# Mixture layer 3: gate and up of every unit in one block of four column groups

## What was changed

In layer 3, every unit's gate and up now run in one block: for each of eight steps of the contraction, gate and up of both experts, in four column groups of one bank (bank 0 for even units, bank 1 for odd). The block waits for both pairs, and the semaphore that frees their slots (`chunk_done`) is raised at its last step. ScalarE and VectorE read their halves of that bank. The loads of the last unit's gate and up are issued by halves in turn (gate, up, gate, up), and TensorE starts on the first halves; the last down pair's first two quarters are issued when TensorE has done those, the other two when it is done with the gate pair. The order of the pairs and the six slots stay.

```diff
@@ -713,14 +713,14 @@
                             sp.dma_start(slot(n)[:, cols], expert_source(L, kind, 2 * u + c)[:, cols]
                                          ).then_inc(pair_part_loaded if q < 3 else slot_loaded[n % NSLOT], 16)
 
-                def load_last_up(j):
+                def load_last_gate_and_up():
                     for h in range(2):
-                        for c in range(2):
-                            n = chunk_no(L, j + c, True)
-                            cols = slice(h * (SLOT // 2), (h + 1) * (SLOT // 2))
+                        cols = slice(h * (SLOT // 2), (h + 1) * (SLOT // 2))
+                        for kind, c in itertools.product(("gate", "up"), range(2)):
+                            n = chunk_no(L, first_chunk(units, kind, units - 1) + c, True)
                             if h == 0:
                                 sp.wait_ge(chunk_done, (G - 1) * per_group + (n - NSLOT + 1))
-                            sp.dma_start(slot(n)[:, cols], expert_source(L, "up", G * 2 * units - 2 + c)[:, cols]
+                            sp.dma_start(slot(n)[:, cols], expert_source(L, kind, G * 2 * units - 2 + c)[:, cols]
                                          ).then_inc(slot_loaded[n % NSLOT] if h else pair_part_loaded, 16)
 
                 def load_extra(c, parts):
@@ -807,15 +807,17 @@
                     sp.wait_ge(early_psum, 2 * L + 1)
                 if L == 2:
                     for j in range(per_group - 2):
-                        if j == first_chunk(units, "up", units - 1):
-                            load_last_up(j)
-                        elif 2 * (j // 2) not in EXTRA_AT and j != first_chunk(units, "up", units - 1) + 1:
+                        if j == first_chunk(units, "gate", units - 1):
+                            load_last_gate_and_up()
+                        elif 2 * (j // 2) not in EXTRA_AT and expert_order(units)[j // 2] not in (("gate", units - 1), ("up", units - 1)):
                             load_unit_chunk(G - 1, j, True, 2 * D if j // 2 == first_chunk(units, "down", SLICE_UNIT) // 2 else 0)
                     for f in range(4):
                         for c in range(2):
                             n = chunk_no(L, per_group - 2 + c, True)
                             cols = slice(f * D, (f + 1) * D)
                             if f == 0:
+                                sp.wait_ge(quarter_free, 4)
+                            elif f == 2:
                                 sp.wait_ge(chunk_done, (G - 1) * per_group + (n - NSLOT + 1))
                             sp.dma_start(slot(n)[:, cols], expert_source(L, "down", G * 2 * units - 2 + c)[:, cols]).then_inc(last_quarter[f], 16)
 
@@ -1455,48 +1457,52 @@
 
                     def hidden(kind, u):
 
-                        outside = extra and (kind, u) == ("gate", 0)
-                        in_halves = extra and (kind, u) == ("up", units - 1)
-                        if in_halves:
-                            pe.wait_ge(pair_part_loaded, 16 * 8)
-                            w = [slot(chunk_no(L, first_chunk(units, kind, u) + c, last)) for c in range(2)]
-                        elif outside:
-                            pe.wait_ge(extra_loaded[0], 16 * sum(len(parts) for parts in EXTRA_PARTS[0:2]))
-                        else:
-                            w = load(kind, u)
+                        w = load(kind, u)
                         b = BANK[0 if kind == "gate" else 1]
                         per_chunk = CH // F
                         for e in range(per_chunk):
                             for kt in range(KT):
                                 if (kind, u, e) == ("gate", 0, 0):
                                     rows_copied(kt)
-                                if in_halves and kt == KT // 2:
-                                    load(kind, u)
-                                if first and (kind, u) == ("gate", 1) and kt % 2 == 0:
-                                    pe.wait_ge((xc_act, xc_dve)[kt // 2 % 2], gather0 // 2 + kt // 4 + 1)
                                 for c in range(2):
                                     q = (u * per_chunk + e) * 2 + c
                                     col = e * KT * F + kt * F
                                     i = mm(b[n_slots * c:n_slots * (c + 1), e * F:(e + 1) * F], x[:, kt, q * n_slots:(q + 1) * n_slots],
-                                           extra_weights(c, kt) if outside else w[c][:, col:col + F], start=kt == 0, stop=kt == KT - 1)
-                                    if outside and kt == KT - 1 and c:
-                                        i.then_inc(extra_psum, 1)
-                                    elif e == per_chunk - 1 and kt == KT - 1 and not outside:
+                                           w[c][:, col:col + F], start=kt == 0, stop=kt == KT - 1)
+                                    if e == per_chunk - 1 and kt == KT - 1:
                                         i.then_inc(chunk_done, 1)
 
                     def gate_and_up(u):
 
-                        w = {kind: load(kind, u) for kind in ("gate", "up")}
+                        outside = extra and u == 0
+                        in_halves = extra and u == units - 1
+                        if outside:
+                            pe.wait_ge(extra_loaded[0], 16 * sum(len(parts) for parts in EXTRA_PARTS[0:2]))
+                        elif not in_halves:
+                            gate = load("gate", u)
+                        if in_halves:
+                            pe.wait_ge(pair_part_loaded, 16 * 10)
+                            up, gate = ([slot(chunk_no(L, first_chunk(units, kind, u) + c, last)) for c in range(2)] for kind in ("up", "gate"))
+                        else:
+                            up = load("up", u)
                         for kt in range(KT):
-                            rows_copied(kt)
+                            if first and u == 0:
+                                rows_copied(kt)
+                            if first and u == 1 and kt % 2 == 0:
+                                pe.wait_ge((xc_act, xc_dve)[kt // 2 % 2], gather0 // 2 + kt // 4 + 1)
+                            if in_halves and kt == KT // 2:
+                                load("gate", u)
+                                load("up", u)
                             for kind, c in itertools.product(("gate", "up"), range(2)):
                                 r0 = n_slots * c + (rows if kind == "up" else 0)
                                 q = 2 * u + c
-                                i = mm(BANK[0][r0:r0 + n_slots, 0:F], x[:, kt, q * n_slots:(q + 1) * n_slots], w[kind][c][:, kt * F:(kt + 1) * F],
-                                       start=kt == 0, stop=kt == KT - 1)
-                                if kt == KT - 1:
+                                w = (extra_weights(c, kt) if outside and kind == "gate" else (gate if kind == "gate" else up)[c][:, kt * F:(kt + 1) * F])
+                                i = mm(BANK[u % 2][r0:r0 + n_slots, 0:F], x[:, kt, q * n_slots:(q + 1) * n_slots], w, start=kt == 0, stop=kt == KT - 1)
+                                if kt == KT - 1 and not (outside and kind == "gate"):
                                     i.then_inc(chunk_done, 1)
-                            if kt % 2 and kt < KT - 1:
+                                elif kt == KT - 1 and c:
+                                    i.then_inc(extra_psum, 1)
+                            if first and u == 0 and kt in (1, 3, 5) or in_halves and kt == KT // 2 - 1:
                                 i.then_inc(quarter_free, 1)
 
                     def hidden_T(u):
@@ -1719,34 +1725,31 @@
                     if last and SPLIT[L]:
                         last_group_by_tile()
                         return
-                    for u in range(units):
-                        if u == 0 and L == 2 and not first:
-
+                    def weights_transposed():
+
+                        pe.wait_ge(p_ready, g * 2 + (2 * G * L + 2))
+                        blocks = WP // P
+                        for block in range(blocks):
+                            for t in range(T):
+                                i = nc.tensor.transpose(BANK[2 + block // 2][:, (block % 2) * S + t * P:(block % 2) * S + (t + 1) * P],
+                                                        PW[:, t * WP + block * P:t * WP + (block + 1) * P], ident)
+                            if block % 2 or block == blocks - 1:
+                                i.then_inc(pwT_psum, 1)
+
+                    def down_and_scatter(u):
+
+                        down(u, 0, 0)
+                        scatter(u, 0, 0)
+                        scatter(u, 0, 1)
+
+                    def units_of_layer3():
+
+                        if not first:
                             for s_ in (xc_act, xc_dve):
                                 pe.wait_ge(s_, g * (gathers // 2) + (gather0 // 2 + gathers // 2))
-                        if u:
```

(70 more changed lines are left out.)

## The program it belongs to

```python
def _hier_moe(h, wg, bg, we, be, w_gate, w_up, w_down):
    ...
    def expert_block(args):
        xblk, eid = args
        return (jax.nn.silu(xblk @ w_gate[eid]) * (xblk @ w_up[eid])) @ w_down[eid]

    yb = lax.map(expert_block, (xb, block_expert)).reshape(cap, D)
    y_s = yb[dest] * w_s[:, None].astype(h.dtype)
    return jnp.zeros((T, D), h.dtype).at[tok_s].add(y_s)
```

## Where the time went without the edit

| what | us |
| --- | --- |
| median of 3 runs | 1142.13 |
| their range | 1141.21 to 1144.4 |
| the profiled execution | 1142.65 |
| its span in the profile | 1140.9 |

### Profiler output for the unedited kernel

The page is one execution under the profiler, slowest core; times in us unless marked ns, Lnnn a source line. Parts: engine busy times, 40 slices in busy tenths (PEclk is TensorE's granted clock), DMA queues, the critical chain, the costliest instruction groups (busy, mean ns, idle before and its releaser), DMA issues.

```text
span 1140.9 us, 15864 instructions
## 1 busy us (share of the span) xinstructions
PE 1050.5 (92%) x6490; PEld 523.7 (46%) x6490; DVE 402.1 (35%) x1070; ACT 221.1 (19%) x509; POOL 1.0 (0%) x6
## 2 busy tenths in 40 slices
PE   9999999999999999999999999878868797779986
PEld 6455455554786455554665545223212332224221
DVE  5776463113546655114645735101100010001003
ACT  2045341111024432111131422000000000001011
POOL 0000000000000000000000000000000000000000
PEclk9999999999999999999999999989998999899999
DMA  9878478986943378995935747999999999999995
GB/s 318 187 200 292 170 269 352 421 338 242 349 158 138 120 268 344 421 396 196 322 143 214 287 152 272 431 428 426 428 429 426 430 427 428 430 426 429 412 423 208
DMA packets 83269, 363.66 MB, mean 319 GB/s; under 512 B 22946, under 2 KB 28420, under 8 KB 59652
## 3 DMA queue, kind: packets, MB, share of 16 engines
q1 hardware_dynamic: 82404, 362.59, 81.1%
q10 hardware_dynamic: 800, 0.17, 0.1%
HBM read 361.69 MB, written 1.05 MB: 318 GB/s over the span
## 4 chain that ended last, share of the span: by engine, by line
PE 66%; DMA 23%; DVE 6%; SPq 3%; ACT 2%; issue 1%; DVEq 0%
DMA weights<-in_expert_w_down_dram 16%; PE bank L1480 12%; PE bank L1033 6%; PE bank L1011 6%; PE bank L1558 5%; PE bank L1606 5%; DMA weights<-in_expert_w_up_dram 4%; PE bank L1538 4%; PE bank L1707 3%; PE bank L1023 2%; PE bank L1845 2%; PE bank L1411 2%; PE bank L1990 2%; DMA weights<-in_expert_w_gate_dram 2%; SPq L852 1%; PE bank L1414 1%
## 5 line engine op out<-in xcount | busy, mean ns | idle before, releaser
L1480 PE MATMUL bank<-weights,mixed 128*32 128x512 f32 x928 | 212.1, 611 | 34.1 <-DMA weights<-in_expert_w_gate_dram 21.5
L1480 PEld LDWEIGHTS bank<-weights,mixed 128*32 128x32 f32 x928 | 58.0, 112 | 176.6 <-issue 166.6
L1011 PE MATMUL bank<-weights,x_transposed 128*128 128x512 f32 x192 | 89.3, 602 | 0.6 <-DMA weights<-in_ab_w_in_dram 0.6
L1033 PE MATMUL bank<-weights,mixed 128*128 128x512 f32 x192 | 89.8, 602 | 0.0
L1558 PE MATMUL bank<-weights,work 128*32 128x512 f32 x464 | 60.6, 666 | 26.7 <-DMA weights<-in_expert_w_down_dram 22.3
L3139 DVE TENSOR_TENSOR work<-work,bank 64x512 f32<-64x512 f32 (+1 forms) x22 | 15.0, 682 | 158.4 <-PE bank L1480 151.3
L3040 DVE COPY work<-bank 64x512 f32<-64x512 f32 (+1 forms) x30 | 20.7, 690 | 119.0 <-PE bank L1558 77.1
L2321 ACT ACTIVATE work<-bank 128x512 f32<-128x512 f32 (+1 forms) x32 | 19.0, 595 | 222.9 <-PE bank L1558 184.0
L1707 PE MATMUL bank<-work,heads_transposed 128*128 128x512 f32 x120 | 56.0, 607 | 4.8 <-ACT work L2321 4.8
L1480 PE MATMUL bank<-weights,projected 128*64 128x256 f32 x512 | 57.0, 381 | 0.0
L3045 DVE COPY work<-bank 128x256 f32<-128x256 f32 (+1 forms) x22 | 10.9, 494 | 125.7 <-PE bank L1509 125.7
(11 more groups left out here) (466 smaller groups left out, 1415.3 us busy)
## 6 DMA issues: line engine op xcount, KB each, us to landing
weights<-in_expert_w_up_dram SPq DMA_DIRECT2D x30, 2048.0 KB, 18.1
weights<-in_expert_w_gate_dram SPq DMA_DIRECT2D x28, 2048.0 KB, 17.7
weights<-in_expert_w_down_dram SPq DMA_DIRECT2D x26, 2048.0 KB, 20.1
weights<-in_moe_w_down_dram SPq DMA_DIRECT2D x16, 2048.0 KB, 14.7
weights<-in_moe_w_gate_dram SPq DMA_DIRECT2D x14, 2048.0 KB, 13.0
weights<-in_moe_w_up_dram SPq DMA_DIRECT2D x12, 2048.0 KB, 15.2
weights<-in_sb_w_in_dram SPq DMA_DIRECT2D x6, 2048.0 KB, 19.6
weights<-in_w_in_dram SPq DMA_DIRECT2D x6, 2048.0 KB, 16.0
```

The costliest lines, as they stand in the source:

```text
L1011: i = mm(BANK[bank or 6 + t][:, :], XT[:, kt, t * P:(t + 1) * P], w[:, kt, :], start=kt == 0, stop=kt == KT - 1)
L1033: i = mm(BANK[bank][:, :], mixT[:, kt, t * P:(t + 1) * P], w[:, kt, :], start=kt == 0, stop=kt == KT - 1)
L1480: i = mm(b[n_slots * c:n_slots * (c + 1), e * F:(e + 1) * F], x[:, kt, q * n_slots:(q + 1) * n_slots], extra_weights(c, kt) if outside els ...
```

## Measured

Slower: a run takes 3.2% more time than it did.

The changed kernel takes 1179.47 us (median of 5 runs, 1175.96 to 1181.11), against 1142.13 us before: ratio 1.0323, 95% interval 1.0311 to 1.0336. It is slower by about 37 us.

What follows compares the result with a forecast made beforehand. Layer 3's weight stream was taken to set the time: 52 us lost in 13 places, less 1.3 us for the dip and about 1 us at the end, rounded down to plus 46 us, gave 1188 us, range 1160 to 1202.

Steps and rivals of the forecast that it cites:

- TensorE's time in that layer is hidden: Mixture layer 3: the weight stream sets the time; TensorE's work is mostly hidden, 64 matmuls taking 7.2 us after the change.
- The slots of the gate pair come free too late: Layer 3, 13 places: slots free only after the up pair lands and the block runs, with one 9.8 us pair queued.
- TensorE will have idled before each block: Layer 3, before each joint block: about 12 us idle lowers the clock, so the block takes about 9.8 us, not 7.2.
- A load issued with no lead loses about 4 us: Layer 3's weight loads: about 4.2 us of lead needed; none loses about 4 us, 13 x 4 = 52 us in all.
- A dip of the stream in the kernel before: Layer 3, load issued at 1057.83: the 1.3 us dip goes; the last unit's shorter work saves about 1 us.
- The strongest way to the other outcome: Layer 3: 2.6 us of lead suffices, clock stays high, 1140 us; chances: within 0.3% 0.06, faster by over 0.3% 0.06.

## Afterwards

### Why the prediction was right, and where a term was off

The forecast was slower, 1188 us, in a range of 1160 to 1202; measured were 1179.47 us.

The main cause, stated outright: in mixture layer 3 the stream of weights sets the time, and the joint block frees the gate pair's slots only after the up pair has landed and the whole block has run. One pair (9.8 us of stream) is then left in the queue, the block takes 8.5 to 10 us, and the next load is issued when the queue is dry or about to be. The stream falls from 428 to 387 GB/s over 400 us, which is 38 us of stream. Two runs show it. With nothing changed in the kernel before but that the gate pass waits for the up pair too, it took 1180.49 us (1.0344 of before). With gate and up apart in the changed kernel, all else kept, it took 1142.87 us (1.0016).

Point by point:

- *TensorE's time in that layer is hidden, so halving it brings nothing.* Right. The block does gate and up in 7.07 us at full clock instead of two passes of 7.06 (the forecast took the length of one pass from rows that show only the block of 64), TensorE's busy time fell by 88 us, and none of it reached the end.
- *The slots of the gate pair come free too late, in 13 places.* Right, and the places are counted: with the joint block in one unit of each group, 4 places, the kernel took 12.8 us more than with gate and up apart everywhere, 3.2 each (2.5 to 3.8 by its interval); the change, with 13 places, took 36.6 us more, or 2.8 each.
- *TensorE will have idled before each block, and the clock will be down.* Right in kind. In the changed kernel TensorE idled 11.8 us on average before the 13 blocks (12 were forecast), the granted clock was 0.50 (1.2 GHz, not 2.4) from 846 to 851 after 9.1 us of idle, and the blocks took 9.3 us on average (8.5 to 10.0). The forecast had all of them at 9.8. The Trainium skill, "TensorE: Matmul & The Clock Gate", section "What's actually happening", says that the throttled clock is the default and that activity releases it. The trace agrees: over 400 us of the layer TensorE was busy 226 us instead of 331, its mean granted clock was 0.79 instead of 0.96, and each of the 13 blocks took longer than 7.07 us. With fillers ahead of the blocks ten of 13 took 7.07 us and the kernel 1163.95 us, so the low clock cost 15 us at least, and by an estimate some 20, since three blocks still were slow.
- *A load issued with no lead loses about 4 us, 13 x 4 = 52 us.* This is the term that was mis-sized. I had read one load in the kernel before, issued 3 us before the pair ahead of it landed, that still cost 1.3 us, and had added the two: 4.2 us of needed lead, all of it lost by a load with none. But a load issued as the last pair landed (856.05 in the changed kernel) cost 3.1 us, not 4.2; the 13 places, some with a little lead, cost 2.8 us each on average; and with the block at full clock, which leaves about 2.6 us of lead, it was 0.9 to 1.4 us, where the forecast had 1.6. So the loss doesn't grow by 1 us for each us of missing lead. The windows tell what the 3 us are: in 2 us no data packet begins (855.0 to 857.0), about half of them before the semaphore and the next issue at 856.05 and about half after it, and about 1 us more is lost as the old pair thins out and the new one starts. The Trainium skill, "DMA: Bandwidth & Descriptors", section "Anatomy of one DMA", gives a DMA a fixed cost of about 2 us beside its bytes, mostly the wait for the write's receipt. That is told there of DMAs issued by GpSimd; here SyncE issues them, and the 2 us fit, but no more than half of them lie before the semaphore. What each half is made of was not taken apart.
- *A dip of the stream in the kernel before, 1.3 us, goes, and the end gains about 1 us.* Not seen in the time. The dip is gone with gate and up apart (436 GB/s from 1057 to 1062, where it was 318), but that kernel is 1.7 us slower than before, not 2 us faster. At the end of that kernel, which keeps the change's last unit, the SiLU and the product now follow the last unit's block one after the other, and the block's second half took 6.26 us, after a wait for its weights; the last down matmuls began at 1126.77 us, where they began at 1127.04 before. Which of the pieces left in costs the 1.7 us was not taken apart.
- *The strongest way to the other outcome, 1140 us, was that 2.6 us of lead are enough and that the clock stays high.* Neither held: with blocks at full clock, which leave that lead, a place still lost 0.9 to 1.4 us, and without fillers none of the 13 blocks ran at full clock throughout.

### What to carry to other kernels

Where loads fill a ring of slots, ask of a merged stage not how long it runs but when it gives its first slot back, and how much is in the queue at that moment: here a load issued as the queue's last pair landed cost 3.1 us of stream, and one issued 2.6 to 3 us ahead still 0.9 to 1.4, so the lead has to be more than 3 us (how much more wasn't measured). Making a hidden engine faster brought nothing here, and what it saved turned into idle time that lowered its own clock. The kernel with the passes kept apart, which keeps TensorE busy for 100 us more in 400 (325.65 against 225.95), was the faster one.

### What was not expected of the hardware

A little idle time can be enough to lose the clock, and fillers that stop early didn't hold it: 4.5 us after the last filler the block took 8.58 us instead of 7.07, and one with 3.27 us of idle before it took 9.89. The length of the gap alone doesn't decide it: in the run whose fillers begin when the gate pair lands, two down passes came after 2.79 us of idle each, and one took 3.64 us at full clock, the other 4.96 at a mean granted clock of 0.73:

```profile
884.08 4.96 PE L1567 MATMUL bank<-weights,work 128*32 128x512 f32 x32 [2.79 <-DMA weights<-in_expert_w_down_dram]
...
980.23 3.64 PE L1567 MATMUL bank<-weights,work 128*32 128x512 f32 x32 [2.79 <-DMA weights<-in_expert_w_down_dram]
```

The price of a low clock is paid after the wait, where it delays the release of the slots: about 2.5 us more of TensorE time at a place (9.6 against 7.07) went with about 2 us more of lost stream (3.1 against 0.9 to 1.4 us).
